# Opening of a two-layer trunk kernel: modulation weights in pairs of shift and scale, first two projection units accumulated by chunks in six banks

## The chip, the cores and the metric

The kernel runs on one core of one Trainium2 chip, as one program. The metric is the device time of one execution in microseconds, median of the timed runs. A core has TensorE (in the profile PE, its weight loads PEld), VectorE (DVE), ScalarE (ACT), GpSimd (POOL) and SyncE (SP), which issues most of the large transfers; each engine works through its own list of instructions in order and waits on semaphores for the others.

## The reference

One inference step of a trunk of two layers over 640 tokens: 128 context tokens and 512 latent tokens, width 1024. What concerns this case is the head of each layer:

```python
sh_a, sc_a, g_a, sh_f, sc_f, g_f = adaln(c, w_ada[l], b_ada[l])   # silu(c) @ w_ada + b_ada, six parts of 1024
h = x * (1.0 + sc_a) + sh_a
qa, ka, va, oa, ia, fa, qb, kb, vb, qc, kc, vc = split_proj(h @ w_in[l])   # 1024 x 2960
ya, Cl, nl, ml = mlstm_mixer(qa, ka, va, oa, ia, fa, ...)
...
```

Context tokens take their modulation from `c_ctx`, latent tokens from `c`. Shift and scale are columns 0 to 2047 of the modulation. After the projection come a matrix-memory mixer (its gates are the columns `ia`, `fa`), two attentions, the output projection and a mixture of experts. All is float32.

## The kernel before

**Units.** Weights come in units of 1 MB: 1024 rows by `UN` = 256 columns, kept as eight chunks of 128 rows (`KD` = 8). The shift and the scale of a layer are eight modulation units, `ADA0` = 8: units 0 to 3 hold the shift, 4 to 7 the scale, and units j and 4 + j together hold shift and scale of the feature chunks 2j and 2j + 1. The projection has twelve units, taken in the order `IN_ORDER` = 6, 0, 1, 2, ...; unit 6 holds the gate columns.

**SP** loads the small constants, the five tiles of x (512 KB each), the eight modulation units, then the projection units. All go through one queue, in this order (L615 is the small helper, L636 the units). The projection of layer 0 has four slots of the ring, so the fifth unit waits until the first has been used.

**TensorE in the opening of layer 0.** `turn_x` (L789, L796) turns x into chunks of features, hT, through eight banks of 512 columns and two for the context tile. Then for each modulation unit eight matmuls make its rows (L816: four row groups of the array side by side), ScalarE copies the rows out (L1452, `arow0`), and two matmuls make columns of them (L806, `first_cols`). After the eighth unit VectorE adds the bias and makes 1 + scale (L1764, L1767, `read_mod`); ScalarE and VectorE, even and odd chunks, apply shift and scale to hT in place (L1458, L1796). Then each projection unit goes through three banks, g = 0, 1, 2, of two token tiles each (the last of one): 16, 16 and 8 matmuls of 128x256 (L995), which the profile shows as two records each. One unit is 80 records.

**Behind the projection.** ScalarE and VectorE copy the banks out to z in turn (L1480, L1985): the bank number 3 x index + g, even ones ScalarE, odd ones VectorE. At fixed places among the banks (index of the unit, g) each engine does a step of the mixer: the turn of the norm's rows after (0, 1) (L1006, copied by VectorE at L1809), the gate logarithms after (0, 2), `gate_rows` after (1, 0) (L848 to L850) with the scans on VectorE (L1849, L1873), the exponentials after (2, 1), `gate_cols` after (3, 0), `start_states` after (3, 1). There are seven banks, used in turn by everything that TensorE does: `jobs.open` takes the next bank, and `room` waits until its content of seven jobs before has been copied out.

Of the kernel before, what the change touches and what calls it, by code (L numbers as in the profile page):

```python
# [17 lines left out]
ALU = mybir.AluOpType  # L18
# [3 lines left out]
P = 128  # L22
D = 1024
KD = D // P
# [171 lines left out]
STEP0 = 6  # L196
STREAM = 4
# [25 lines left out]
for _stage, _steps in (  # L223
        ("cond", ("sig_c", "silu_c", "maskb", "hmod", "modT", "arow", "acol")),
# [143 lines left out]
def program(nc, A, table):  # L368
    ev = Events(table)
    with ExitStack() as ctx:  # L370
# [135 lines left out]
        for l in range(DEPTH):  # L506
            needed, used = [], []
            if l == 0:
# [102 lines left out]
        def _(eng):  # L611
# [7 lines left out]
            for t in range(NT):  # L619
                ld(x[:, t, :], A["x_all"][t * P:(t + 1) * P, :], "ld_x", t)  # L620
            holder = {}
            for l in range(DEPTH):

                for u in order[l]:
                    if l > 0 and u == (l, "in", IN_ORDER[1]):
                        eng.wait_ge(*ev.at("ld_o", l - 1, NT - 1, 1))
                    if u == (0, "ada", ADA0 - 1):
                        ld(bada[:, :, :].rearrange("p l n -> p (l n)"), A["bada_T"], "ld_bada")
# [89 lines left out]
        def _(eng):  # L718
# [79 lines left out]

            eng.wait_ge(*ev.at("ld_ident"))
            eng.wait_ge(*ev.at("silu_c"))  # L800
            turn_x()

            def first_cols(u):
                eng.wait_ge(*jobs.empty("AR", u))
                for i in range(2):
                    last = eng.matmul(ada_ps[:, 4 * u + 2 * i:4 * u + 2 * i + 2], arow0[:, u, i * P:(i + 1) * P], K["csum"],  # L806
                                      start=True, stop=True)
                last.then_inc(*pe.event("acol", 0, u))

            for u in range(ADA0):  # L810
                w = unit_view((0, "ada", u))
                bk = jobs.open("AR", u)
                eng.wait_ge(*jobs.room())
                for kk in range(2):
                    for j in range(4):
                        last = eng.matmul(bk[32 * j:32 * j + 32, 0:UN], cond[:, 2 * j + kk, :], w[:, 2 * j + kk, :],  # L816
                                          start=(kk == 0), stop=(kk == 1))
                last.then_inc(*jobs.filled())
                ev.table[("unit_used", 0, "ada", u)] = ev.table[("full", jobs.n - 1)]
                if u > 0:  # L820
                    first_cols(u - 1)
            first_cols(ADA0 - 1)
            for l in range(DEPTH):
# [154 lines left out]
                for idx, n in enumerate(IN_ORDER):  # L978
                    w = unit_view((l, "in", n))
                    nw = min(UN, D_IN - n * UN)  # L980
                    for g in range(3):
                        bk = jobs.open("Z", l, n, g)
                        eng.wait_ge(*jobs.room())
                        if l == 0 and idx == 0 and g < 2:
                            for who in ("act", "dve"):
                                eng.wait_ge(*ev.at("hmod", who, 2 * g))
                        for i, t in enumerate(range(2 * g, min(2 * g + 2, NT))):
                            if l > 0 and idx == 0:
                                for j in range(2):
                                    eng.wait_ge(*jobs.empty("H", l, t, j))  # L990
                            if l == 0 and idx == 0 and t == 1:
                                for who in ("act", "dve"):
                                    eng.wait_ge(*ev.at("hmod", who, 1))
                            for k in range(KD):
                                last = eng.matmul(bk[:, i * UN:i * UN + nw], hTv[:, k, t * P:(t + 1) * P],  # L995
                                                  w[:, k, 0:nw], start=(k == 0), stop=(k == KD - 1))
                            if l > 0 and idx == 0 and t < NT - 2:
                                turned_rows(t + 2)
                        jobs.fill(last, "Z", l, n, g)
                        if g == 2:  # L1000
                            ev.table[("unit_used", l, "in", n)] = ev.table[("full", jobs.number(("Z", l, n, g)))]
# [5 lines left out]
                        if (idx, g) == (1, 0):  # L1007
                            gate_rows()
                        if (idx, g) == (3, 0):
                            gate_cols()  # L1010
                        if (idx, g) == (3, 1):
                            start_states()
# [387 lines left out]
        def _(eng):  # L1400
# [40 lines left out]
            copied = []  # L1441
            for k in range(0, KD, 2):
# [6 lines left out]
            for u in range(ADA0):  # L1449
                bk = jobs.bank("AR", u)  # L1450
                eng.wait_ge(*jobs.full("AR", u))
# [1364 lines left out]
```

## Time and profile before

| | |
|---|---|
| timed runs | 1648.49 us median of 3 (1648.45 to 1649.04) |
| span of the profiled execution (first to last instruction) | 1645.8 us |
| TensorE busy / share of the span | 1496.8 us / 91% |
| ScalarE, VectorE, GpSimd busy | 355.9, 605.0, 371.5 us |
| moved by DMA | 356.30 MB |

The span is what the profiler saw between the first and the last instruction of one execution; the timed runs hold what lies around it as well, so a sum made on the span is some 2.7 us under the median. Busy shares are means over stages that are bound by different things; this case is about the first 110 us.

### The profile page before, as it was taken

Reading aid. Unit: us, or ns where it says so; the run is one execution under the profiler, and the core shown is the slowest. Engines: PE = TensorE matmul, PEld = TensorE weight load, DVE = VectorE, ACT = ScalarE, POOL = GpSimd, SP = SyncE. Lnnn points to the kernel's source line nnn. Section 1 sums busy time; section 2 is a strip of 40 time slices with the busy share of each in tenths; the row PEclk is TensorE's granted clock in tenths of the full one; section 3 lists DMA queues with packets and bytes.
Section 4 is the critical chain, followed back from the end, with each engine's and each line's share of the span. In section 5 each row is a group of like instructions: output and inputs, shape, how many; then the busy total and the mean of one; then the engine's idle time right before and its main releaser. Section 6 shows DMA issues by size and latency. Waiting matters only on the chain.

```text
span 1645.8 us, 23813 instructions
## 1 busy us (share of the span) xinstructions
PE 1496.8 (91%) x8901; PEld 1044.6 (63%) x8901; DVE 605.0 (37%) x1452; ACT 355.9 (22%) x912; POOL 371.5 (23%) x491
## 2 busy tenths in 40 slices
PE   6999999998998998887999999999798899988774
PEld 4889889675887433332588989967487754334231
DVE  1301333766366211111450133466629732111116
ACT  2111111664001111110141111256411111111003
POOL 1000033522542121110110001453256132112100
PEclk8999999999998999998999999999999999999887
DMA  9321112774606999998522111176160579999934
GB/s 370 90 79 59 38 57 74 266 269 162 263 39 255 406 420 419 420 367 337 199 85 66 57 61 62 38 267 252 41 256 26 218 298 420 419 421 406 378 129 173
DMA packets 75761, 356.30 MB, mean 216 GB/s; under 512 B 21153, under 2 KB 24481, under 8 KB 40833
## 3 DMA queue, kind: packets, MB, share of 16 engines
q1 hardware_dynamic: 41184, 291.58, 45.0%
q0 software_dynamic: 21888, 48.83, 8.4%
q10 hardware_dynamic: 12576, 14.37, 2.6%
q8 instruction: 73, 1.20, 0.3%
q14 instruction: 40, 0.32, 0.1%
HBM read 344.37 MB, written 33.12 MB: 229 GB/s over the span
## 4 chain that ended last, share of the span: by engine, by line
PE 65%; DMA 20%; DVE 5%; POOL 3%; issue 3%; ACT 1%; SPq 1%; ACTq 0%; POOLq 0%; DVEq 0%
PE bank L995 24%; PE bank L1342 11%; DMA ring<-in_w_exp 7%; DMA z<-in_w_exp 6%; PE bank L1224 4%; PE bank L1361 4%; DMA hT<-in_w_exp 3%; PE bank L739 2%; PE bank L1147 2%; PE bank L775 2%; PE bank L1121 2%; DMA att<-mod_rows 2%; DMA att<-bias_full 1%; DMA z<-in_w_ada 1%; PE bank L766 1%
## 5 line engine op out<-in xcount | busy, mean ns | idle before, releaser
L995 PE MATMUL bank<-ring,hT 128*128 128x256 f32 (+1 forms) x1920 | 411.5, 374 | 2.4 <-ACT hT L1458 2.4
L995 PEld LDWEIGHTS bank<-ring,hT 128*128 128x128 f32 x1920 | 353.4, 191 | 47.4 <-issue 2.9
L1342 PE MATMUL bank<-ring,att 128*64 128x512 f32 (+1 forms) x448 | 181.9, 625 | 11.9 <-DMA z<-in_w_exp 10.2
L1342 PE MATMUL bank<-z,att 128*64 128x512 f32 (+1 forms) x416 | 167.2, 625 | 21.0 <-DMA hT<-in_w_exp 10.6
L1224 PE MATMUL bank<-ring,hT 128*128 128x256 f32 x640 | 142.9, 382 | 1.6 <-ACT hT L1620 1.1
L2728 POOL DMA_INDIRECT expert_rows<-att,cur x38 | 38.7, 1018 | 422.4 <-DVE att L2441 402.9
L1224 PEld LDWEIGHTS bank<-ring,hT 128*128 128x128 f32 x640 | 121.0, 191 | 17.8 <-issue 1.9
L2428 DVE TENSOR_TENSOR att<-att,bank 128x256 f32<-128x256 f32 x38 | 16.0, 421 | 312.7 <-ACT att L1704 312.7
L1342 PEld LDWEIGHTS bank<-ring,att 128*64 128x64 f32 (+1 forms) x448 | 60.1, 155 | 84.3 <-issue 82.2
L1342 PEld LDWEIGHTS bank<-z,att 128*64 128x64 f32 (+1 forms) x416 | 54.9, 152 | 81.4 <-issue 80.6
L1361 PE MATMUL bank<-z,att 128*64 128x512 f32 (+1 forms) x208 | 85.2, 625 | 12.2 <-DMA ring<-in_w_exp 12.2
L1361 PE MATMUL bank<-ring,att 128*64 128x512 f32 (+1 forms) x224 | 92.4, 622 | 2.5 <-DVE att L2447 2.5
L1985 DVE COPY z<-bank 128x512 f32<-128x512 f32 (+3 forms) x36 | 21.0, 583 | 195.8 <-PE bank L995 195.7
L1342 PE MATMUL bank<-hT,att 128*64 128x512 f32 (+1 forms) x160 | 79.7, 656 | 12.3 <-DMA ring<-in_w_exp 12.3
L1480 ACT ACTIVATE z<-bank 128x512 f32<-128x512 f32 (+2 forms) x36 | 18.6, 516 | 295.8 <-PE bank L995 295.8
L1704 ACT ACTIVATE att<-bank 128x256 f32<-128x256 f32 x38 | 14.6, 385 | 313.4 <-PE bank L1342 313.4
L1635 ACT ACTIVATE att<-bank,sm 128x384 f32<-128x384 f32 (+2 forms) x100 | 55.5, 560 | 89.1 <-DVE sm L2050 45.1
L2441 DVE COPY att<-bank 128x512 f32<-128x512 f32 x38 | 26.3, 692 | 122.7 <-PE bank L1361 122.7
L2047 DVE TENSOR_REDUCE sm<-bank 128x1 f32<-128x384 f32 (+2 forms) x100 | 50.4, 532 | 40.1 <-PE bank L1093 26.8
L766 PE MATMUL bank<-const 128*128 128x128 f32 x400 | 55.4, 308 | 2.3 <-DVE att L2395 2.3
L766 PEld LDWEIGHTS bank<-const 128*128 128x128 f32 x400 | 54.0, 222 | 4.2 <-issue 4.1
L1326 PEld LDWEIGHTS bank<-const,att 128*128 128x128 f32 x320 | 35.3, 141 | 27.4 <-issue 27.4
(382 smaller groups left out, 2190.0 us busy)
## 6 DMA issues: line engine op xcount, KB each, us to landing
ring<-in_w_exp SPq DMA_DIRECT2D x84, 1024.0 KB, 18.7
z<-in_w_exp SPq DMA_DIRECT2D x78, 1024.0 KB, 19.9
ring<-in_w_ada SPq DMA_DIRECT2D x41, 1024.0 KB, 5.8
ring<-in_w_in SPq DMA_DIRECT2D x24, 1024.0 KB, 5.0
hT<-in_w_exp SPq DMA_DIRECT2D x20, 1024.0 KB, 18.4
att<-in_w_exp SPq DMA_DIRECT2D x10, 1024.0 KB, 22.0
z<-expert_rows ACTq DMA_DIRECT2D x20, 512.0 KB, 8.0
ring<-in_w_out SPq DMA_DIRECT2D x8, 1024.0 KB, 7.1
```

What stands on the lines that cost most here:

```text
L739: last = eng.matmul(ada_ps[32 * j:32 * j + 32, P:P + UN], cond[:, 2 * j + kk, :], w[:, 2 * j + kk, :], start=(kk == 0), stop=(kk == 1))
L766: eng.matmul(ada_ps[:, 0:P], ident, K["ones"], start=True, stop=True)
L775: last = eng.matmul(bk[:, :], diag[:, k * NT + t, :], o12[:, t, k, half * 512:(half + 1) * 512], start=(k == 0), stop=(k == 1))
L995: last = eng.matmul(bk[:, i * UN:i * UN + nw], hTv[:, k, t * P:(t + 1) * P], w[:, k, 0:nw], start=(k == 0), stop=(k == KD - 1))
L1121: last = eng.transpose(bk[:, j * P:(j + 1) * P], c["p"][:, i % 3, s, j * P:(j + 1) * P], ident)
L1224: last = eng.matmul(bk[:, i * UN:(i + 1) * UN], hTv[:, k, t * P:(t + 1) * P], w[2 * half + i][:, k, :], start=(k == 0), stop=(k == KD - 1))
L1326: last = eng.transpose(bank[k // 4][:, (k % 4) * P:(k % 4 + 1) * P], e["xg"][:, j, k * P:(k + 1) * P], ident)
L1342: last = eng.matmul(bank[2 + j][c * m_:(c + 1) * m_, :], e["xT"][:, j, k * P + c * m_:k * P + (c + 1) * m_], wv[c][:, :, k, :], start=(k = ...
L1361: last = eng.matmul(bank[5 + half][c * m_:(c + 1) * m_, :], e["hmT"][:, j, k * P + c * m_:k * P + (c + 1) * m_], wv[c][:, k, half * 512:(h ...
L1635: eng.activation(c["p"][:, i % 3, s, 0:nk], bk[:, 0:nk], ACT.Exp, bias=sm[:, 0, u:u + 1], accum_out=sm[:, 1, u:u + 1]).then_inc(*jobs.free ...
L2047: eng.tensor_reduce(sm[:, 0, 2 * i + s:2 * i + s + 1], bk[:, 0:nk], AX, ALU.max).then_inc(*dve.step())
L2728: eng.indirect_dma_start(y_dram[l], bass.IndirectOffsetOnAxis(ap=cur[:, 2 + j:3 + j], axis=0), e["ob"][:, j, :], None, bounds_check=last_r ...
```

## The change

The modulation units are loaded in pairs (0, 4), (1, 5), (2, 6), (3, 7). A pair gives shift and scale of two feature chunks, so their hT can be shifted and their share of the projection accumulated before the next pair is known. The first two projection units (6 and 0) are loaded between the pairs and hold six banks open at once; a part is one unit, one pair of chunks, all five token tiles: 10 matmuls. The x tiles are loaded behind the first pair, and turned after it. The mixer's steps of layer 0 come later in the order of banks (`GATES`), since the first two units now end together; the turn of the norm's rows comes after both. Layer 1 is as before.

```diff
+PAIRS = ADA0 // 2
+GATES = ({"rows": (2, 0), "exps": (3, 0), "cols": (3, 2), "states": (4, 0)},
+         {"rows": (1, 0), "exps": (2, 1), "cols": (3, 0), "states": (3, 1)})
...
             if l == 0:
-                needed += [(l, "ada", i) for i in range(ADA0)]
-                used += needed
-            units = [(l, "in", n) for n in IN_ORDER] + [(l, "ada", u) for u in range(ADA0, N_ADA)]
+                first = [(l, "ada", u) for j in range(PAIRS) for u in (j, PAIRS + j)]
+                units = first[0:2] + units[0:1] + first[2:4] + units[1:2] + first[4:] + units[2:]
...
+            def first_rows(j):
+                bk = jobs.bank("AR", min(j, 1))
+                if j > 1:
+                    eng.wait_ge(*ev.at("arow", 0, "pair", j - 1))
+                for s, u in enumerate((j, PAIRS + j)):
+                    w = unit_view((0, "ada", u))
+                    for kk in range(2):
+                        for q in range(4):
+                            last = eng.matmul(bk[32 * q:32 * q + 32, s * UN:(s + 1) * UN], cond[:, 2 * q + kk, :], w[:, 2 * q + kk, :],
+                                              start=(kk == 0), stop=(kk == 1))
...
+                def part(n, j):
+                    w = unit_view((0, "in", n))
+                    for who in ("act", "dve"):
+                        eng.wait_ge(*ev.at("hmod", who, j))
+                    for g in range(3):
+                        bk = jobs.bank("Z", 0, n, g)
+                        for i, t in enumerate(range(2 * g, min(2 * g + 2, NT))):
+                            for k in (2 * j, 2 * j + 1):
+                                last = eng.matmul(bk[:, i * UN:(i + 1) * UN], hTv[:, k, t * P:(t + 1) * P], w[:, k, :],
+                                                  start=(i == 0 and k == 0), stop=(k == KD - 1), skip_group_check=True)
...
+                one, two = IN_ORDER[0:2]
+                part(one, 0)
+                first_rows(1)
+                part(two, 0)
+                first_cols(1)
+                first_rows(2)
+                part(one, 1)
+                first_cols(2)
+                first_rows(3)
+                part(two, 1)
+                first_cols(3)
+                for j in (2, 3):
+                    part(one, j)
+                    part(two, j)
...
+            jobs.open("AR", 0)
+            first_rows(0)
+            first_cols(0)
             turn_x()
...
-                        if (l, idx, g) == (0, 0, 1):
+                        if (l, idx, g) == (0, 1, 2):
                             bk = jobs.open("LNT")
...
+            for j in range(PAIRS):
+                first_shift(j)
+                if j + 1 < PAIRS:
+                    first_rows(j + 1)
...
+            for j in range(PAIRS):
+                if j > 0:
+                    first_mod(j)
+                first_shift(j)
```

The last two pieces are ScalarE's loop (a shift of its chunk, then the copy of the next pair's rows) and VectorE's (bias and 1 + scale of a pair, then the shift of its chunk). A shift is one operation on the 128 context columns and one on the 512 latent columns.

On TensorE the opening read, before (turns of x L789 and L796, modulation rows L816 and columns L806, projection L995, norm turn L1006; rows, columns repeated for each unit where lines are left out):

```order
L789 MATMUL bank<-const,x 128x128 x32
L796 MATMUL bank<-const,x 128x128 x8
L816 MATMUL bank<-ring,cond 32x256 x8
L816 MATMUL bank<-z,cond 32x256 x8
L806 MATMUL bank<-const,att 128x2 x2
...
L806 MATMUL bank<-const,att 128x2 x4
L995 MATMUL bank<-ring,hT 128x256 x32
L1006 MATMUL bank<-const,htmp 128x64
L995 MATMUL bank<-ring,hT 128x256 x24
```

and with the change it starts (rows L810, columns L822, turns L792 and L799, parts L843):

```order
L810 MATMUL bank<-ring,cond 32x256 x8
L810 MATMUL bank<-z,cond 32x256 x8
L822 MATMUL bank<-const,att 128x2 x4
L792 MATMUL bank<-const,x 128x128 x32
L799 MATMUL bank<-const,x 128x128 x8
L843 MATMUL bank<-ring,hT 128x256 x10
L810 MATMUL bank<-z,cond 32x256 x16
L843 MATMUL bank<-ring,hT 128x256 x10
L822 MATMUL bank<-const,att 128x2 x4
L810 MATMUL bank<-z,cond 32x256 x16
L843 MATMUL bank<-ring,hT 128x256 x10
L822 MATMUL bank<-const,att 128x2 x4
```

The turns stand behind the first pair, and ten projection matmuls stand between each piece of the modulation where all 64 of its rows and 16 of its columns stood ahead of the first.

On SP the first loads of the program were:

```order
L615 DMA cs<-in_c_T 128x16
L615 DMA const<-in_const 128x130
L615 DMA x<-in_x_all 128x1024 x5
L636 DMA ring<-in_w_ada 128x2048
L636 DMA z<-in_w_ada 128x2048 x6
L615 DMA bada<-in_bada_T 128x96
L636 DMA z<-in_w_ada 128x2048
L636 DMA ring<-in_w_in 128x2048 x2
```

and are now:

```order
L618 DMA cs<-in_c_T 128x16
L618 DMA const<-in_const 128x130
L618 DMA bada<-in_bada_T 128x96
L639 DMA ring<-in_w_ada 128x2048
L639 DMA z<-in_w_ada 128x2048
L618 DMA x<-in_x_all 128x1024 x5
L639 DMA ring<-in_w_in 128x2048
L639 DMA z<-in_w_ada 128x2048 x2
L639 DMA ring<-in_w_in 128x2048
L639 DMA z<-in_w_ada 128x2048 x4
```

The x tiles moved behind two modulation units, and the first two projection units (`ring<-in_w_in`) moved ahead of the last six and the last four of them.

On VectorE, where the projection's first banks are copied out (lnT is the norm's turned rows, `z<-bank` the copies, the MEMSETs begin the gates, `att<-bank,att` begins the scans), the order before was:

```order
L1809 COPY lnT<-bank 128x64
L1985 COPY z<-bank 128x2x256
L1826 MEMSET att 128x540
L1827 MEMSET att 36x640
L1828 MEMSET small 36x6
...
L1839 SCALAR_TENSOR_TENSOR att<-small 128x5x4
L1841 SCALAR_TENSOR_TENSOR att<-small 128x5x4
L1985 COPY z<-bank 128x2x256
L1862 TENSOR_TENSOR att<-bank,att 36x128 x5
```

and now is:

```order
L1888 COPY lnT<-bank 128x64
L2064 COPY z<-bank 128x2x256
L1905 MEMSET att 128x540
L1906 MEMSET att 36x640
L1907 MEMSET small 36x6
...
L1920 SCALAR_TENSOR_TENSOR att<-small 128x5x4
L2064 COPY z<-bank 128x2x256
L2064 COPY z<-bank 128x256
L1941 TENSOR_TENSOR att<-bank,att 36x128 x5
```

Two bank copies now stand between the gates and the scans, and the copy of lnT still stands ahead of the first bank copy.

## Rows read from the trace of the kernel before

**Rows 1.** The page: its head and the chain by engine.
```profile
span 1645.8 us, 23813 instructions
...
PE 65%; DMA 20%; DVE 5%; POOL 3%; issue 3%; ACT 1%; SPq 1%; ACTq 0%; POOLq 0%; DVEq 0%
```

**Rows 2.** The chain of waits, 0 to 140 us: start, duration, what.
```profile
6.73 20.62 DMA z<-in_w_ada
...
27.39 1.93 PE bank L816 x16
...
39.19 16.06 PE bank L995 x64
...
55.45 10.56 PE bank L995 x48
66.01 0.34 PE bank L848 x2
...
69.42 34.73 PE bank L995 x160
```

**Rows 3.** The timeline of the opening: start, duration, engine, line, operation [idle before].
```profile
7.42 0.45 PE L789 MATMUL bank<-const,x 128*128 128x128 f32 x1 [7.42 <-DMA x<-in_x_all]
...
11.26 5.65 PE L789 MATMUL bank<-const,x 128*128 128x128 f32 x29 [0.80 <-DMA x<-in_x_all]
...
16.75 1.04 PE L796 MATMUL bank<-const,x 128*128 128x128 f32 x8
...
17.72 1.07 PE L816 MATMUL bank<-ring,cond 128*32 128x256 f32 x16
17.83 0.69 DVE L1790 COPY hT<-bank 128x512 f32<-128x512 f32 x1 [0.18 <-PE bank L796]
...
19.59 0.61 PE L806 MATMUL bank<-const,att 128*128 128x2 f32 x4
...
25.07 1.07 PE L816 MATMUL bank<-z,cond 128*32 128x256 f32 x16 [1.81 <-DMA z<-in_w_ada]
```

**Rows 4.** Transfers of the modulation weights: issue ns, first and last start, then landing.
```profile
L636 SPq DMA_DIRECT2D z<-in_w_ada x7: 432/445/479, 4.8 to 8.2; - x7
L636 SPq DMA_DIRECT2D ring<-in_w_ada x1: 486/486/486, 4.2 to 4.2; - x1
...
DMA to landing us min/median/max: 9.5/17.1/24.2
```

**Rows 5.** Groups by form, 0 to 60 us: ScalarE's shift, busy us, mean ns.
```profile
L1458 ACT ACTIVATE hT<-hT,modT 128x128 f32<-128x128 f32 x8 | 3.2, 479 | 1.9 <-DVE modT L1767 1.9
...
L1458 ACT ACTIVATE hT<-hT,modT 128x384 f32<-128x384 f32 x4 | 2.5, 691 | 0.0
```

**Rows 6.** Windows: length, busy us of each engine, then granted clock, DMA.
```profile
25.00:27.00 2.00, 1.93 (x20) 1.26 (x20) 0.00 (x0) 0.38 (x1) 0.00 (x0) 0.80 1.05 438
27.00:37.00 10.00, 9.35 (x65) 5.41 (x64) 0.15 (x1) 1.15 (x3) 3.48 (x6) 0.50 1.02 416
39.00:43.00 4.00, 3.81 (x9) 3.10 (x10) 2.48 (x9) 3.87 (x8) 0.00 (x0) 0.50 0.99 322
43.00:45.00 2.00, 2.00 (x10) 1.70 (x10) 0.00 (x0) 0.00 (x0) 0.00 (x0) 0.93 1.06 304
```

**Rows 7.** The timeline of 39 to 110 us: bank copies, gates, scans.
```profile
39.20 7.00 ACTq L1410 DMA_DIRECT2D bias_shifted<-in_rpb_pad  x1
...
55.49 0.22 DVE L1809 COPY lnT<-bank 128x64 f32<-128x64 f32 x1 [12.88 <-PE bank L1006]
55.75 0.69 DVE L1985 COPY z<-bank 128x512 f32<-128x512 f32 x1
...
59.14 0.38 ACT L1480 ACTIVATE z<-bank 128x256 f32<-128x256 f32 x1 [10.16 <-PE bank L995]
...
63.65 0.17 DVE L1841 SCALAR_TENSOR_TENSOR att<-small 128x20 f32<-128x20 f32 x1
...
76.88 0.82 DVE L1873 TENSOR_TENSOR att<-att 36x640 f32<-36x640 f32 x1
```

More of the change, by code:

```diff
@@ L618, in _ @@
             ld(const[:, 0:NFIRST], A["const"][:, 0:NFIRST], "ld_ident")
-            for t in range(NT):
-                ld(x[:, t, :], A["x_all"][t * P:(t + 1) * P, :], "ld_x", t)
+            ld(bada[:, :, :].rearrange("p l n -> p (l n)"), A["bada_T"], "ld_bada")
             holder = {}
@@ L797, in turn_x @@
                     last.then_inc(*jobs.filled())
+            def first_rows(j):
[8 more added lines that the diff above has]
+                                              start=(kk == 0), stop=(kk == 1))
+                last.then_inc(*pe.event("arows", 0, "pair", j))
+                for u in (j, PAIRS + j):
+                    ev.table[("unit_used", 0, "ada", u)] = ev.table[("arows", 0, "pair", j)]
@@ new lines, in first_cols @@
+            def first_cols(j):
+                eng.wait_ge(*ev.at("arow", 0, "pair", j))
+                if j > 0:
+                    eng.wait_ge(*ev.at("modT", 0, "pair", j - 1))
+                for u in (j, PAIRS + j):
+                    for i in range(2):
+                        last = eng.matmul(ada_ps[:, 4 * u + 2 * i:4 * u + 2 * i + 2], arow0[:, u, i * P:(i + 1) * P], K["csum"],
+                                          start=True, stop=True)
+                last.then_inc(*pe.event("acol", 0, "pair", j))
@@ L799, in _ @@
             eng.wait_ge(*ev.at("ld_ident"))
             eng.wait_ge(*ev.at("silu_c"))
+            jobs.open("AR", 0)
+            first_rows(0)
+            first_cols(0)
             turn_x()
[L803 to L821, printed above, removed]
@@ L977, in _, with project_in @@
                     turned_rows(1)
-                for idx, n in enumerate(IN_ORDER):
+                def project_in(idx, n, g):
                     w = unit_view((l, "in", n))
                     nw = min(UN, D_IN - n * UN)
-                    for g in range(3):
[L982 to L1001, printed above, removed]
-                        if (l, idx, g) == (0, 0, 1):
@@ new lines, in project_in @@
+                    bk = jobs.open("Z", l, n, g)
+                    eng.wait_ge(*jobs.room())
+                    for i, t in enumerate(range(2 * g, min(2 * g + 2, NT))):
+                        if l > 0 and idx == 0:
+                            for j in range(2):
+                                eng.wait_ge(*jobs.empty("H", l, t, j))
+                        for k in range(KD):
+                            last = eng.matmul(bk[:, i * UN:i * UN + nw], hTv[:, k, t * P:(t + 1) * P],
+                                              w[:, k, 0:nw], start=(k == 0), stop=(k == KD - 1))
+                        if l > 0 and idx == 0 and t < NT - 2:
+                            turned_rows(t + 2)
@@ new lines, in project_in @@
+                    jobs.fill(last, "Z", l, n, g)
+                    if g == 2:
+                        ev.table[("unit_used", l, "in", n)] = ev.table[("full", jobs.number(("Z", l, n, g)))]
+                if l == 0:
+                    first_units()
+                for idx, n in enumerate(IN_ORDER):
+                    for g in range(3):
+                        if l > 0 or idx > 1:
+                            project_in(idx, n, g)
+                        if (l, idx, g) == (0, 1, 2):
```

97 lines of the change are left out of this document (64 added, 33 removed).

## The prediction

> **What bounds the kernel now.** I read the page first, then the chain of waits of the first 140 us, then the timeline of the opening, and last the windows for the granted clock. The page gives a span of 1645.8 us of which TensorE holds 65% of the chain and DMA 20% [rows 1]. The profiled execution's span is 2.7 us under the median of the timed runs (1648.5); I make the sum against the span and add the 2.7 back.
>
> The change only touches the opening of layer 0, so the question is what ends last there. The chain shows three stretches [rows 2]. Up to 27.4 us it is one DMA: the modulation weights are landing. From 27.4 to 39.2 it is TensorE finishing the last modulation rows and columns, then the first shift. From 39.2 us it is the input projection on TensorE, without a wait until past 104 us. So everything ahead of 39.2 is waiting for modulation, and everything after is TensorE at work: what the change gives is the projection work that TensorE can do before it is at the same place now, less what it does later.
>
> The reference point for the sum is the end of the second projection unit (column units 6 and 0, 160 matmul records, two per instruction). In the row of 160 records that starts at 69.42, a record takes 34.73 / 160 = 0.217 us, and 48 of them belong to the second unit: it ends at 69.42 + 48 x 0.217 = 79.8 us. By then TensorE has also done the small norm turn and the gate rows, which take 69.42 - 66.01 = 3.4 us [rows 2].
>
> **When the data land.** SP's order becomes: small constants, modulation pair 0, the five x tiles, unit 6, pair 1, unit 0, pairs 2 and 3. TensorE takes up x tiles 1 and 4 at 7.42 and 11.26 us as they arrive, so 512 KB takes 1.28 us, and two such loads are in by 7.4 [rows 3]. The eight modulation units land from 4.2 + 9.5 = 13.7 to 8.2 + 24.2 = 32.4 us, 2.67 us for each MB [rows 4]. With those two rates the new order lands pair 0 at 7.5 and 10.1, the last x tile at 16.5, unit 6 at 19.2, pair 1 at 24.5, unit 0 at 27.2, pair 2 at 32.5, pair 3 at 37.9. The last modulation unit is thus 5.5 us later than before, which is the price of pulling two projection units forward in the same stream. The point is whether TensorE notices.
>
> **When TensorE starts projecting.** Pair 0 is turned into shift and scale while x is still landing: rows and columns of two units are 2 x 1.07 + 2 x 0.61 = 3.4 us [rows 3] from 10.1 at the latest, done near 14, ahead of the last x tile. From the last x tile (11.26) to the last copy out of the banks (17.83 + 0.69) took 7.26 us [rows 3]; the same work from 16.5 ends at 23.8. Then the shift of chunks 0 and 1: ScalarE took 0.48 us for 128 and 0.69 us for 384 columns [rows 5], so 0.48 + 0.80 for 128 and 512; ScalarE's last copy is half a microsecond ahead of VectorE's. TensorE can start at 24.9, against 39.2 now: 14.3 us earlier.
>
> **What it does from there.** Eight parts (two units, four chunk pairs) of 20 records: 8 x 4.34 = 34.7 us. The rows of pairs 1 to 3, which stood ahead of the projection, now stand between the parts: 6 x 1.07 = 6.4 us, and their columns 6 x 0.61 = 3.7 us [rows 3]. Sum 44.8, end at 69.7 us.
>
> Does anything in this stretch make TensorE wait? By the sum, rows of pair 1 come at 29.2 (landed 24.5), the first part of unit 0 at 31.4 (27.2), rows of pair 2 at 36.9 (32.5), rows of pair 3 at about 45 (37.9): four to seven microseconds of slack each, so the later landing is covered; were the stream that much slower, it would show one for one. A part also waits for the shifts of its pair, behind the columns: VectorE's two small operations, then 1.28 us on ScalarE, some 1.9 us, while TensorE does rows of the next pair for 2.1 us. That cover is thin, 0.2 us; I cost it at nothing and allow 0.5 us. The copies of rows out of the bank (one 128x512 copy in place of two of 128x256) lie beside the parts.
>
> **What follows the two units.** All six banks fill at the end. On VectorE the copy of the norm's turned rows stands ahead of the copy of unit 6's middle bank. Now the norm turn comes only after the two units, so this copy (0.22 us) and then the bank copy (0.69 us) [rows 7] run while TensorE waits for that very bank to start the third unit: 0.2 + 0.9 + some 0.3 of hand-over, 1.4 us in all with the turn, of which 1.2 is a new wait. Queued behind it are the gates: from their first bank copied to their last operation took 63.65 + 0.17 - 59.14 = 4.7 us [rows 7], so they are ready at about 75. The gate rows are now wanted one bank of projection (32 records, 6.9 us) after 71.1, at 78.0: three microseconds of slack. The scans end some 12 us after the gates' rows (76.88 + 0.82 against 66.01 now [rows 7, 2]), and the columns are wanted after two more banks and one more unit, 27.8 us later: covered. POOL's state loads wait for a unit of pair 2, now about 39 us, and are first wanted past 70. ScalarE's issue of the bias tables blocked it for 7.0 us [rows 7]; it moves to about 53 to 61, just ahead of the first bank copy near 62, and costs nothing if it is no longer than now.
>
> **The sum.** At 71.1 the change has done all that the reference point holds except the gate rows: 71.1 + 3.4 = 74.5 against 79.8, 5.3 us earlier. In terms: 14.3 earlier start, less 10.1 of rows and columns that moved behind the start, plus 2.2 that the half clock takes at the projection's start now (16.06 - 64 x 0.217 [rows 2]), less 1.2 of new wait. After that TensorE stays the bound of the projection and every later stage hangs on its own events, so 5.3 us go through to the end: span 1640.5, time 1643.2.
>
> **The unknown: the clock.** It was granted at 0.50 from about 26 to 43 us: it fell after TensorE had been idle for 1.81 us ahead of a batch of rows, and it rose only after some four microseconds of dense projection; nine microseconds of rows and columns that kept TensorE busy did not raise it [rows 3, 6]. In the new order TensorE is idle for about two microseconds between the last turn of x (near 23) and the first part at 24.9, a hole as long as the one after which it fell. Nothing before shows such a hole between dense work on both sides, so the price is bounded: nothing, if the clock holds; if it falls, four microseconds at half rate as at 39.19, which cost 2.2 there. I take nothing, since full turns stand ahead of the hole and full parts behind it, and keep 2.2 for the range, twice that if it falls again.
>
> **The rivals.**
> (a) The clock falls once in the hole: gain 5.3 - 2.2 = 3.1, time 1645.4. For it speaks the fall at 26 us; against it that the neighbours there were thin rows, here dense ones.
> (b) The clock stays at half through the whole mixed stretch. Slower. Rows and columns stand between all of the first four parts, and the profile shows such work leaving the clock at 0.50 from 27 to 37 us [rows 6]. Each microsecond of full-rate work then costs another; the stretch from 24.9 to the last columns is 27.5 us of such work, so 1643.2 + 27.5 = 1670.7 if it lasts to the end. The change loses from 5.3 us of full-rate work onward. Against it: a part at half rate is 8.7 us of nothing but dense projection, twice what raised the clock at 43 us. The Trainium skill (TensorE: Matmul & The Clock Gate, section "A second HAM failure mode: psum-queue depth-cycling") says that a kernel which cycles through banks with small pauses between its groups of matmuls can make the clock fall and rise again and again; this change cycles through six banks. By that rule this rival would come, but the parts here follow without a pause by the sum, and the trace of before has no such loop to test it on.
> (c) The saved time is lost again right behind, at most 0.2% remaining: the third unit waits for all its banks and the gate rows wait for the gates. The gates have 3 us of slack, so they would have to be 5 us later than summed to make a wait of 2; with the 1.2 already counted the gain would be about 2.5, time 1646. For it: three engines' queues meet there; against it: each piece is measured.
> (d) The pair order does nothing, because the stream and not TensorE sets the start: TensorE would then wait at pair 3 until 37.9. The slack of seven microseconds speaks against it; with the stream 7 us slower the gain is as summed, beyond that it falls one for one. It is in (c)'s chance.
>
> **How the numbers follow.** Forecast 0.55, a little faster than it (x turned with an early clock, no wait behind the norm) included; (a) 0.25, (b) 0.07, (c) with (d) 0.13. About 0.2%, 3.3 us, is what a measurement here tells from no change: faster means under 1645.2. Case (a) sits on that line, and I give it half to each side: faster 0.55 + 0.12 + a little of (c) = 0.69; same 0.23; slower 0.08. The likeliest is 1643.2. Its own bounds: 1640.6 if the new wait (1.2), the columns' tails (0.6) and a quicker turn of x (0.8) all go the good way; 1647 with the clock falling twice or with (c). Range 1640.4 to 1647.0, which leaves out (b) and a bit on either side.
>
> **What would show it.** Right: in the chain projection records start near 25 us and run with rows between them to about 70; the windows there show 1.00; the first wait behind is at the third unit, about a microsecond, released by VectorE's bank copy; gate rows near 78 without a wait. Wrong: a stretch at 0.50 between 25 and 50, a wait on a modulation load after 25 us, or waits on hT ahead of the parts.

## The result, and the profile after

| | before | changed |
|---|---|---|
| timed runs, median (lowest to highest), 19 each | 1646.07 us (1641.89 to 1655.13) | 1641.62 us (1635.05 to 1646.10) |
| span of the profiled execution | 1645.8 us | 1639.8 us |

The ratio is 0.9965, with a 95% interval of 0.9952 to 0.9979: the change saves 5.8 us, between 3.5 and 7.9. The two medians are 4.5 us apart, which lies inside that interval. A second set of 12 runs gave 0.9981 (0.9962 to 1.0000). The three runs known ahead lay at the upper side of what the same kernel does: 19 of them cover 13 us, with a median 2.4 us lower.

The page of the changed kernel, its head and the chain by engine (before: [rows 1]):

```profile
span 1639.8 us, 23864 instructions
...
PE 66%; DMA 20%; DVE 5%; POOL 3%; issue 3%; ACT 1%; SPq 1%; ACTq 0%; POOLq 0%; DVEq 0%
```

The shares are those of before; what moved is in the opening. The chain of waits of the changed kernel, 0 to 125 us (start, duration, what), answers to [rows 2]. There L792 is the turn of x, L810 the modulation rows, L822 their columns, L843 the parts, L1036 the later projection, L896 to L898 the gate rows, and L909 to L926 the gate columns with two small turns behind them:

```profile
5.31 11.26 DMA x<-in_x_all
...
16.62 5.83 PE bank L792 x29
...
23.64 1.21 ACT hT L1508 x2
...
25.12 4.55 PE bank L843 x20
29.67 1.86 PE bank L810 x32
31.54 4.51 PE bank L843 x20
36.05 0.79 PE bank L822 x8
...
51.17 17.37 PE bank L843 x80
68.54 0.22 PE bank L1054
...
68.78 0.23 DVE lnT L1888
...
69.04 0.70 DVE z L2064
...
69.88 7.14 PE bank L1036 x32
77.02 0.34 PE bank L896 x2
...
80.43 27.82 PE bank L1036 x128
...
109.30 1.14 PE bank L926 x16
110.43 8.79 PE bank L1036 x32
```

The long DMA is now x, and projection starts at 25.12 where it started at 39.19. From there to 68.54 TensorE is never released by anything but itself: rows and columns stand between parts, and no modulation load appears. The first wait is the one for VectorE's two copies, 68.76 to 69.88. The last row is the one that was not foreseen: 32 records of the same projection take 8.79 us, where the 32 at 69.88 take 7.14. Before, the bank behind the small turns of the gate columns took 7.10:

```profile
105.19 1.14 PE bank L878 x16
106.33 7.10 PE bank L995 x32
```

The transfers of the modulation weights in the changed kernel (issue ns, first and last start; then DMA to landing in us, least, median, most) answer to [rows 4]:

```profile
L639 SPq DMA_DIRECT2D z<-in_w_ada x7: 432/444/2913, 2.6 to 10.1; - x7
...
DMA to landing us min/median/max: 5.4/19.0/27.9
```

The last modulation unit lands at 10.1 + 27.9 = 38.0 us. Windows of the changed kernel (the columns of [rows 6]) show the clock:

```profile
16.00:22.00 6.00, 5.38 (x27) 5.38 (x28) 1.99 (x3) 1.80 (x3) 0.00 (x0) 0.53 1.01 421
22.00:25.00 3.00, 1.32 (x13) 1.08 (x10) 2.18 (x5) 2.39 (x4) 0.00 (x0) 1.00 1.02 423
25.00:50.00 25.00, 24.88 (x191) 19.78 (x192) 2.07 (x8) 4.19 (x7) 3.46 (x6) 1.00 0.81 319
50.00:70.00 20.00, 18.87 (x92) 16.39 (x91) 2.39 (x10) 3.46 (x5) 0.00 (x0) 1.00 0.30 76
104.00:110.00 6.00, 6.00 (x48) 5.18 (x46) 0.96 (x2) 0.60 (x1) 0.00 (x0) 1.00 0.29 56
111.00:113.00 2.00, 2.00 (x6) 1.61 (x5) 0.00 (x0) 0.00 (x0) 0.00 (x0) 0.50 0.69 287
```

The third number from the end of a row is the granted clock. It is about half while x is turned, full from 22 to 110 us, and 0.50 again at 111, although TensorE is busy for all of that window and for 6.00 of the 6.00 us shown ahead of it.

For all kernels below one event serves as the mark of how far the opening has come: the VectorE copy of turned keys, 96 x 512, that follows the same bank of projection everywhere. On VectorE's timeline before it stands here (start, duration, engine, line, operation [idle before]):

```profile
125.40 0.69 DVE L1892 TENSOR_SCALAR ring<-bank 96x512 f32<-96x512 f32 x1 [7.35 <-PE bank L901]
```

and in the changed kernel here:

```profile
120.80 0.69 DVE L1971 TENSOR_SCALAR ring<-bank 96x512 f32<-96x512 f32 x1 [10.16 <-PE bank L949]
```

It is 4.6 us earlier, in both traces of the changed kernel. The mark is read from one execution each, but is free of what later stages add.

### The profile page after: what moved, and what is told of

Its sections match the earlier page's. It is cut to its first block, busy times and chain, and to the rows that moved or that the text cites. A ratio compares the mean times of both kernels' runs of the same rounds, so it can differ in the third digit from the quotient of the medians.

```text
span 1639.8 us, 23864 instructions
## 1 busy us (share of the span) xinstructions
PE 1493.6 (91%) x8901; PEld 1043.9 (64%) x8901; DVE 606.2 (37%) x1454; ACT 354.3 (22%) x904; POOL 370.4 (23%) x491
## 4 chain that ended last, share of the span: by engine, by line
PE 66%; DMA 20%; DVE 5%; POOL 3%; issue 3%; ACT 1%; SPq 1%; ACTq 0%; POOLq 0%; DVEq 0%
PE bank L1036 22%; PE bank L1390 11%; DMA ring<-in_w_exp 9%; DMA z<-in_w_exp 4%; PE bank L1272 4%; PE bank L1409 4%; DMA hT<-in_w_exp 3%; PE bank L742 2%; PE bank L843 2%; PE bank L1195 2%; PE bank L769 2%; PE bank L778 2%; PE bank L1169 2%; DMA att<-mod_rows 2%; PE bank L757 1%
## 5 line engine op out<-in xcount | busy, mean ns | idle before, releaser
L1036 PE MATMUL bank<-ring,hT 128*128 128x256 f32 (+1 forms) x1760 | 376.1, 373 | 1.1 <-DVE z L2064 1.1
L1036 PEld LDWEIGHTS bank<-ring,hT 128*128 128x128 f32 x1760 | 323.0, 191 | 41.9 <-issue 1.6
L1272 PEld LDWEIGHTS bank<-ring,hT 128*128 128x128 f32 x640 | 120.7, 191 | 17.7 <-issue 1.9
L769 PE MATMUL bank<-const 128*128 128x128 f32 x400 | 59.6, 323 | 2.2 <-DVE att L2474 2.2
L769 PEld LDWEIGHTS bank<-const 128*128 128x128 f32 x400 | 58.3, 237 | 4.2 <-issue 4.0
```

What stands on the lines that cost most here:

```text
L769: eng.matmul(ada_ps[:, 0:P], ident, K["ones"], start=True, stop=True)
L1272: last = eng.matmul(bk[:, i * UN:(i + 1) * UN], hTv[:, k, t * P:(t + 1) * P], w[2 * half + i][:, k, :], start=(k == 0), stop=(k == KD - 1))
```

## The experiments

The theory: the gain is overlap, projection done while modulation loads are still landing. The rival: the gain is the clock. Before, TensorE ran at 0.50 from 26 to 43 us [rows 6]; in the changed kernel it runs at 1.00 there, and by the rival anything that keeps the clock up would gain as much. Later runs ask where the gain goes behind 69 us. Ratios are against the kernel before in the same set of runs. Starts and marks are of one trace each; a minus is earlier.

| run | projection starts | mark, against before | median, us | ratio (95%) |
|---|---|---|---|---|
| changed, again | 25.10 | -4.6 | 1641.63 | 0.9981 (0.9962 to 1.0000) |
| parts after all modulation | 44.31 | +7.0 | 1650.81 | 1.0011 (0.9996 to 1.0027) |
| units loaded last | 34.62 | +5.3 | 1650.70 | 1.0024 (1.0007 to 1.0040) |
| before, kept warm | 37.68 | -3.5 | 1643.85 | 0.9978 (0.9958 to 0.9998) |
| x first | 22.44 | -6.3 | 1641.50 | 0.9961 (0.9944 to 0.9977) |
| bank copy first | 25.21 | -5.7 | 1639.79 | 0.9961 (0.9941 to 0.9981) |
| changed, warm | 22.27 | -9.1 | 1639.02 | 0.9959 (0.9942 to 0.9977) |
| x first, bank copy first, warm | 21.86 | -9.0 | 1636.65 | 0.9936 (0.9918 to 0.9955) |
| warm, bank copy first | 22.49 | -10.1 | 1636.59 | 0.9927 (0.9904 to 0.9950) |
| the same again | 24.25 | -6.6 | 1637.62 | 0.9940 (0.9918 to 0.9962) |
| that, gate columns apart | 22.45 | -9.8 | 1640.15 | 0.9960 (0.9945 to 0.9975) |
| changed, gate columns apart | 24.77 | -6.3 | 1643.02 | 0.9963 (0.9950 to 0.9976) |

**Parts after all modulation.** Rows and columns of all pairs first, as before the change, then the eight parts; loads and banks stay as changed.

```diff
-                part(one, 0)
-                first_rows(1)
-                part(two, 0)
...
-                for j in (2, 3):
+                for j in range(1, PAIRS):
+                    first_rows(j)
+                    first_cols(j)
+                for j in range(PAIRS):
```

> Everything as in the changed kernel (order of loads, x behind pair 0, six banks, mixer steps moved), but no part of the projection stands between the pairs: rows and columns of all four pairs come first, then the eight parts. Theory A (the gain is projection work done while modulation is still landing): the parts start after pair 3 has landed and been turned into shift and scale, near 41 us in place of 25.1, and the first two units end at 75.5 to 77.5 in place of 68.5, the two microseconds being a clock that may be at half. Against the changed kernel 7 to 9 us slower, against the kernel before between 0 and 3 us slower. Rival B (the clock staying full is the gain): the end of the two units moves only if the granted clock falls. Rival C (the order of loads is the gain): the two units end at 68.5 as in the changed kernel.

The chain of this kernel from 38 us, and its windows:

```profile
38.16 3.61 PE bank L810 x32
...
42.45 1.87 PE bank L822 x8
44.31 37.51 PE bank L843 x160
```

```profile
30.00:44.00 14.00, 10.86 (x80) 5.98 (x80) 1.04 (x4) 2.74 (x5) 3.54 (x6) 0.50 1.00 386
44.00:49.00 5.00, 5.00 (x13) 4.02 (x14) 1.44 (x7) 1.20 (x2) 0.00 (x0) 0.50 0.73 154
```

The parts start 19.2 us later than in the changed kernel and the two units end at 81.82, where 75.5 to 77.5 was expected; the mark comes 11.6 us later, more than the overlap alone was to be worth. The windows say why: with nothing dense between the rows the clock is at 0.50 again, rows of a pair take 3.61 in place of 1.86, columns 1.87 in place of 0.79, and the 160 records of the parts 37.51 in place of 35.45 (the sum of the L843 rows of the changed kernel). The one edit removes overlap and full clock together. By the ratio its timed runs lie only 1.8 us above before (-0.7 to +4.4) where the mark is 7.0 later; its profiled execution was the slowest of its twelve, and why the total shows less than the mark is open.

**Units loaded last.** The order of work stays, but the two projection units land behind all modulation.

```diff
-                units = first[0:2] + units[0:1] + first[2:4] + units[1:2] + first[4:] + units[2:]
+                units = first + units
...
```

A second line of the edit keeps the loads of x behind pair 0.

> The changed kernel with its instruction order, but the two projection units are loaded behind all four pairs of modulation weights (x still behind pair 0). Theory A: the first part waits for unit 6, which now lands near 35 us, and the 43.4 us of mixed work that follow start there: the two units end at 78 to 81 in place of 68.5, some 10 to 12 us slower than the changed kernel and 4 to 6 slower than the kernel before. Pulling the two units forward in the stream is then half of the change. Rival C in its other form (loads are early enough whatever their order): no difference to the changed kernel.

Its chain starts with the late unit:

```profile
9.94 24.34 DMA ring<-in_w_in
...
34.62 6.61 PE bank L843 x20
```

The first part waits for its weights until 34.28 and then starts at half clock (6.61 us for 20 records, 4.55 in the changed kernel). The two units end at 80.10, within the 78 to 81 expected. The interleaving is worth nothing without the loads that feed it: this is the one kernel slower than before outside its interval.

**Before, kept warm.** The kernel before with unread matmuls of the identity on itself, 128x128, into the next free bank, between the last modulation units and ahead of the projection.

```diff
+            def warm(n):
+                for _ in range(n):
+                    eng.wait_ge(*ev.at("free", jobs.n - BANKS))
+                    eng.matmul(jobs.psum[jobs.n % BANKS][:, 0:P], ident, ident, start=True, stop=True)
...
+                warm((0, 0, 0, 8, 3, 4, 4, 0)[u])
             first_cols(ADA0 - 1)
+            warm(8)
```

> The kernel before, with 27 matmuls of 128x128 more that nobody reads, put where TensorE waits between 23 and 39 us, so that the granted clock stays at full; nothing else is changed. Theory A: the last modulation unit still lands at 32.4 us, so the projection starts near 36.7 in place of 39.2, and its first microseconds are not at half rate: 2.5 + 2.2 = 4 to 5 us less at the start of the gate rows. That would be most of what the change brings (6.4 us at the same place), without any reordering; the change would still be 1.5 to 2.5 us ahead. Rival B (the change is nothing but a clock kept full): the same as the change, 6 us or more. If the clock does not answer to these matmuls: no difference to the kernel before.

Its windows, and the first row of its projection in the chain:

```profile
25.00:37.00 12.00, 11.90 (x127) 8.81 (x125) 1.59 (x7) 2.76 (x8) 3.47 (x6) 1.00 1.01 413
38.00:43.00 5.00, 5.00 (x25) 4.41 (x24) 1.48 (x4) 3.36 (x7) 0.00 (x0) 1.00 1.02 318
```

```profile
37.68 14.05 PE bank L1002 x64
```

The clock stays at 1.00 where it was 0.50 [rows 6]; the projection starts 1.5 us earlier and its first 64 records take 14.05 in place of 16.06 [rows 2]. These two make the 3.5 us of the mark, where 4 to 5 were expected. They come from work that computes nothing, so the rival is true in part. The Trainium skill (TensorE: Matmul & The Clock Gate, section "What's actually happening") says that throttled is the resting state and activity releases it; this trace agrees, 1.00 with the unread matmuls against 0.50 without.

**X first.** The x tiles loaded and turned ahead of the first pair, as before the change.

```diff
...
+            turn_x()
             jobs.open("AR", 0)
...
             first_rows(0)
             first_cols(0)
-            turn_x()
...
```

> The changed kernel, but x is loaded ahead of pair 0 again and turned ahead of its rows and columns. Theory A: the turns of x then lie under the landing of pair 0 (x in at 11.3, pair 0 at 16.5), so the parts start near 22 us in place of 25.1; the later loads are as they were and just in time, and the two units end near 65.6 in place of 68.5: 2 to 3 us faster than the changed kernel, 7 to 8 than the kernel before. Rival D (the opening is bound by the stream of loads and not by TensorE): the parts then wait for unit 0 near 27 and pair 2 near 32.5, and the gain is 0 to 1.

```profile
22.44 7.24 PE bank L842 x20
29.68 1.86 PE bank L809 x32
```

In its chain, above, the first part starts 2.7 us earlier than in the changed kernel and takes 7.24 in place of 4.55, so that the second step stands at 29.68 against 29.67: the head start is eaten to the last hundredth, and the two units end at 68.55, not at the 65.6 expected. A window shows the clock:

```profile
22.00:27.00 5.00, 4.56 (x11) 3.70 (x12) 0.00 (x0) 0.19 (x1) 0.00 (x0) 0.50 1.01 419
```

This is rival (a), the fall in the hole, at 2.7 us where the prediction had 2.2. It came where rows and columns stand ahead of the hole, not turns of x. The third unit starts at 69.89 as in the changed kernel, and yet the mark is 1.7 us better; that is the fall at 110 us, which this execution lacks (below).

**Bank copy first.** VectorE copies the norm's turned rows after the gates, not ahead of the bank that TensorE wants.

```diff
-                    bk = jobs.bank("LNT")
-                    eng.wait_ge(*jobs.full("LNT"))
-                    eng.tensor_copy(lnT[:, :], bk[:, 0:64]).then_inc(*jobs.freed("LNT"))
...
                             gates()
+                            if l == 0:
+                                bk = jobs.bank("LNT")
...
```

> The changed kernel with one move on VectorE: the copy of the norm's turned rows comes after the gates, so that the middle bank of unit 6 is copied out as soon as it is full, before the two units end. Theory A (the wait of the third unit is this queue order): no wait at the third unit, which starts at 68.8 in place of 69.9, and the gates are ready some 5 us earlier, which nobody waits for: 1.1 us less from there on. Rival: another engine holds the bank, then the wait stays.

```profile
51.26 17.37 PE bank L843 x80
68.64 0.20 PE bank L1054
68.84 7.10 PE bank L1036 x32
...
109.36 8.79 PE bank L1036 x32
```

The wait of 1.1 us is gone from the chain and the mark gains 1.1 (-5.7 against -4.6). The gate rows come 1.1 us earlier too and still do not wait. The fall behind the gate columns stays, 8.79.

**Changed, warm.** The same unread matmuls in the changed kernel: ahead of and among the first rows, between the first tiles of x, and in the hole behind the turns. A later run gives the wait-free bank copy to it as well.

```diff
...
+            warm(8)
             jobs.open("AR", 0)
             first_rows(0)
+            warm(3)
             first_cols(0)
+            warm(1)
             turn_x()
+            warm(7)
```

> The changed kernel with the same idle matmuls in TensorE's waits before the first part and nothing else. In the changed kernel the clock is at half from about 15 to 22 us, and 29 turns of x take 5.8 us there, where 29 at full rate would take 3.3. Theory A: the parts start near 22.9 in place of 25.1, and 2.2 us less at the third unit. Rival (the copies of x out of the banks and not the turns set the start): less than 0.5 us.

```profile
16.25 3.39 PE bank L792 x29
...
22.27 4.55 PE bank L853 x20
...
67.03 7.14 PE bank L1050 x32
...
107.59 7.10 PE bank L1050 x32
```

In its chain the turns take 3.39 in place of 5.83, the parts start 2.85 us earlier, and all of that arrives at the third unit. The bank behind the gate columns takes 7.10: no fall. With the kernel before kept warm, there are four cases by the mark: before 0, before warm -3.5, changed warm -9.1, and changed -4.6 with the fall. Without the fall the changed kernel would stand at -6.3, as x first does from the same start of the third unit. With the clock full on both sides, then, the overlap is worth 9.1 - 3.5 = 5.6 us. What half clock costs in the opening is 3.5 in the old order and 9.1 - 6.3 = 2.8 in the new, so 0.7 of the 6.3 is the rival's, and the fall takes 1.7. Each case but the changed kernel is a single trace; by the timed runs this one cannot be told from the changed kernel (0.9959 against 0.9981 in the same set, with intervals that overlap).

**X first, bank copy first and warm together.** The edits of the two runs above, with the unread matmuls placed ahead of the turns, among them, and around the first rows and columns:

```diff
...
+            warm(8)
+            turn_x()
             jobs.open("AR", 0)
...
             first_rows(0)
+            warm(3)
             first_cols(0)
+            warm(7)
-            turn_x()
```

> x loaded and turned ahead of pair 0, the bank copy ahead of the norm copy, and some 30 matmuls of 128x128 that nobody reads where TensorE waits before the first part, so that the clock does not fall. Theory A: with x first the parts started at 22.4 but the first of them took 7.2 us in place of 4.5, at half clock; kept at full, x is turned 1.5 us sooner and the parts start at 20.5 to 21 and run at 4.5 each, the loads just keep up, and the two units end near 64 in place of 68.5. With the bank wait gone, 5 to 6 us less than the changed kernel at the third unit, 9 to 11 less than the kernel before at 125 us. Rival D (the stream of loads binds then): waits on unit 0 or pair 2, and the two units end at 66 or later.

With the clock held most of the head start of x is kept: the parts start at 21.86, not at the 20.5 to 21 expected, and the two units end at 65.28 in place of 64. The third unit starts 4.4 us earlier than in the changed kernel, where 5 to 6 was expected. The mark is at -9.0 with the fall in the trace (8.79 for the bank at 106.00), and the ratio is 0.9936.

**Changed, again**, without an edit, for a second trace and a second set:

> The changed kernel once more, unaltered, for a second trace of it. If the fall of the clock after the gate columns (110.4 us, 1.9 us lost) belongs to the order of the work, it stands in this trace too and the gain at 125 us is again 4.6 us; if it belongs to when that stretch falls against the clock's own steps, it is absent here or elsewhere and the gain at 125 us is between 4.6 and 6.5. The rest of the program is the same work, so its stages should agree with the first trace within what a DMA-bound stage varies, 1 to 4 us.

The mark is at -4.6 again, the fall is there again (8.79 us from 110.42), and the ratio's interval reaches 1.0000.

**Warm, bank copy first**: the edits of "changed, warm" and of "bank copy first", one code in two sets. Theory E, in this run and the two behind it, is that the fall comes from the gate columns standing in one piece, at some moments and not at others. By it the first set was to have the fall again and a mark of -8.4, against -10.2 if the fall comes and goes by chance. The second was to repeat the first part of the opening within 0.3 us, and to put the mark at -10.1 without the fall or -8.2 with it.

> The changed kernel kept warm before the first part, and the bank copy ahead of the norm copy on VectorE: the two edits that gave 2.6 us and 1.1 us each by themselves at the third unit. [...] Rival (the fall comes and goes by chance, or with the state of the chip): the two edits add up, 10.2 us.

> The kernel kept warm with the bank copy first once more, unaltered. [...] The time should be 0.5% to 0.9% under the kernel before.

The first put the mark at -10.1, without the fall that theory E expected of it; the second at -6.6, with it and with a later start. The chain of the first, and of the second:

```profile
106.63 7.10 PE bank L1050 x32
```

```profile
2.11 7.07 DMA ring<-in_w_ada
...
10.29 2.01 PE bank L808 x8
...
18.42 3.19 PE bank L792 x29
...
108.39 8.79 PE bank L1050 x32
```

In the second the first modulation unit landed at 9.18 (in the first TensorE used it at 7.40), and TensorE ran out of unread matmuls ahead of it and was idle for 2.00 us. A window of it shows the clock behind that wait:

```profile
10.00:14.00 4.00, 4.00 (x33) 2.48 (x25) 0.00 (x0) 0.00 (x0) 0.00 (x0) 0.57 1.02 411
```

Eight unread matmuls took 2.01 us, and the last turns of x stood behind the unread ones until 18.42 (16.46 in the first). The parts start 1.8 us later than in the first and the fall at 108 takes 1.7, which together are the 3.5 between the two marks. The unread matmuls stand in TensorE's own queue, so when data is late they are late too. Timed, the two sets gave 0.9927 and 0.9940; with "x first, bank copy first, warm" (0.9936) they are the three best, and their intervals overlap.

**Gate columns apart.** `gate_cols` cut in two, its 0.7 us of columns one bank earlier and the 1.5 us of small turns where they were, in the warm kernel and in the changed one.

```diff
+                def gate_ends():
...
-                        if (idx, g) == GATES[l]["cols"]:
+                        if (idx, g) == ((3, 1) if l == 0 else GATES[l]["cols"]):
                             gate_cols()
+                        if (idx, g) == GATES[l]["cols"]:
+                            gate_ends()
```

> As the run before, and the gate columns of layer 0 are done in two pieces one bank of the projection apart (0.7 us and 1.5 us in place of 2.2 together). Theory E: no fall of the clock there, and all edits add up: 10 to 10.5 us ahead of the kernel before at 125 us, 5.5 to 6 ahead of the changed kernel, near 0.6% of the time of the kernel before. Rival: the fall is not a matter of these columns, and stays, 8.4 us.

> The changed kernel with the gate columns in two pieces and nothing else. Theory E: the fall at 110.4 us is gone, the bank of projection after the columns takes 7.1 us in place of 8.8, and the gain on the kernel before at 125 us is 6.4 to 6.5 us in place of 4.6: the whole of what the opening gained. Rival: the fall stays, or moves to another place of the projection, 4.6 us.

The chain of the changed kernel with the split:

```profile
105.19 3.65 PE bank L1038 x16
...
110.40 7.10 PE bank L1038 x32
```

Neither trace has the fall, and the marks are -9.8 (10 to 10.5 was expected) and -6.3 (6.4 to 6.5). Neither is evidence that the split prevents the fall: x first, "changed, warm" and the first warm run with the bank copy lack it with the columns whole. The timed runs show no gain from the split (0.9963 against 0.9965 and 0.9981, 0.9960 against 0.9927 and 0.9940).

## Why the prediction was right in part, and where it failed

As a ratio to its own base the forecast was 1643.2 / 1648.49 = 0.9968, and 0.9965 was measured, but the step that carries the opening's gain to the end failed, and so did the base. That the two ratios lie so close is luck: the opening gained 1.2 us more than the sum, 1.9 of it were lost behind, and in the profiled executions later stages gave 1.4 back, which no run explains.

- **When the data land**: pair 0 at 10.1, last x at 16.5, last modulation unit at 37.9 were summed; first use at 10.23 and 16.62, landing at 38.0.
- **Start of the projection**: 24.9 summed, 25.12 measured, with the wait of 1.8 us between turns and first part. The 29 turns took 5.83 us at about half clock; they had taken 5.65 before [rows 3]. The time taken over was right, and that 2.4 us of it were the clock's (3.39 when kept warm) was not seen.
- **Parts, rows and columns, 44.8**: mis-sized by 1.4, it was 43.4. Rows of a pair take 1.86 and not 2.14: a group's 1.07 holds a tail that runs beside the next group, and two units took 19.59 - 17.72 = 1.87 before as well [rows 3]. Columns take 0.79 and not 1.22, the parts 35.45 and not 34.7. In the sum's own terms the 10.1 of rows and columns behind the start came to 8.0. No part waited for a shift or a load, so the thin cover of 0.2 us held.
- **The new wait of 1.2**: 1.1 measured, on VectorE's copies, shown by the run that removes it. The gate rows followed at 77.02 without a wait (78.0 summed).
- **The sum at the gate rows**: 5.3 summed. The changed kernel has done at 80.43 - 7.14 = 73.3 what was done at 79.8 before: 6.5. The 3.4 us that the prediction reads as norm turn and gate rows are the gate rows alone; the turn is in both sides of the sum, so nothing changes by it.
- **"5.3 us go through to the end"** is the step that failed: what comes behind the gate rows was put at nothing. Of the 6.5 us, 4.6 are left at the mark: 1.7 go in the bank at 110.43, which runs at 0.50 (8.79 against 7.10), and 0.2 is what the sum by records is off, since x first, with the same third unit and no fall, has 6.3 at the mark. The prediction looked for clock falls only up to the first 25 us of dense projection and took everything behind as TensorE's steady rate. The fall follows 2.2 us of narrow matmuls, which stood there before too, with 7.10 for the bank behind them. It came in five of the eleven traces with the interleaving (changed twice, bank copy first, x first and warm, second warm run). It did not come in the other six, two of which have the columns apart, nor in "parts after all modulation" or the two traces of the old order. In x first the bank starts within 0.01 us of the changed kernel's, 110.44, and takes 7.10, so its place in time does not decide it. What does is open.
- **The base and "2.7 us under the median"**: in all but two executions of this study the time is 1.8 to 2.1 us above the span; 2.7 was the distance of one execution to the median of others. The absolute miss, 1643.2 - 1641.6 = 1.6, is 0.9 of this and 0.7 of the span (1640.5 against 1639.8).
- **From the mark to the total**: the profiled span gains 6.0 of which the mark holds 4.6. The rest lies in later stages and is within what executions of one kernel differ by, 11 to 13 us; the ratio's interval, 3.5 to 7.9, holds 4.6, 5.3 and 6.5 alike.

The unknown, the clock in the hole at 23 to 25 us, was taken at nothing and cost nothing (1.00 from 22 us on). Rival (a) did not come in the changed kernel and came in x first. Rival (b), half clock through the mixed stretch, is refuted: 25 to 70 us stand at 1.00. The Trainium skill (TensorE: Matmul & The Clock Gate, section "A second HAM failure mode: psum-queue depth-cycling") puts such falls and rises down to small pauses of TensorE between groups of matmuls on cycled banks. Here six banks were cycled with hardly a pause (24.88 of 25.00 us busy) at 1.00, so its condition did not arise and this trace does not test it. Rivals (c) and (d) did not come: gates and loads kept their slack.

Of the two theories overlap holds: by the marks it is 5.6 us of the 6.3 that the opening gains without the fall. The timed runs bear it out as far as they go: without the interleaving the gain is gone (1.0011, from 0.9996, against 0.9979 at most). They do not separate the kernel before kept warm (0.9958 to 0.9998) from the changed one. The clock is a second source that the change hardly draws on: it trades 3.5 us of half clock for 2.8, and then meets a fall of 1.7 that other traces of the same order lack.

## What to carry to other kernels

When work is pulled forward into a stretch of waiting, price two things apart: what is overlapped, and what the busier engine does to its own clock; run the old order with idle matmuls to see how much of the gain needs no reordering at all. Loads must be reordered with the work, or the new order is slower than the old. Take the distance of span and timed run from the same execution, and a gain of a few microseconds from more than three runs, since a stage far behind the edit can move by more.

## What was not expected of the hardware

- The granted clock fell under a fully busy TensorE (6.00 of 6.00 us ahead of it) behind 2.2 us of narrow matmuls, at a price of 1.7 us, and came and went between executions of one code (106.63 with 7.10, 108.39 with 8.79).
- With unread 128x128 matmuls ahead of and among them, rows and columns ran at 1.00 for 12 us. Without, once the clock had fallen behind an idle of 1.81 us [rows 3], they stood at 0.50, though TensorE was busy for 9.35 of 10 us [rows 6].
- The profile's clock column is no reading ahead of the first change that it shows; durations tell. In the kernel before it shows 1.00 from 10 to 18 us, though 29 turns of x take 5.65 us there [rows 3] and 3.39 in the changed kernel kept warm.
